# Reordering the work inside one pair of RWKV heads: value products among first corrections, a root and two small groups moved

**Profile.** One profiled execution on the slowest core, in us unless ns is written; L12 is line 12 of the kernel. 1 busy time (PEld: TensorE's weight loads), 2 busy tenths in 40 slices (PEclk: granted clock), 3 DMA queues, 4 the chain that ended last, 5 costly groups with the idle time before them and its releaser, 6 DMA issues.

```text
span 599.4 us, 20193 instructions; the slowest of 8 cores (591.8 to 599.4 us)
## 1 busy us (share of the span) xinstructions
PE 548.8 (92%) x9212; PEld 496.9 (83%) x9212; DVE 263.1 (44%) x812; ACT 163.2 (27%) x411; POOL 1.6 (0%) x6
## 2 busy tenths in 40 slices
PE   4999696999999989899999999999998898878898
PEld 3888585776788877778789999999997798878898
DVE  2666989985667676674432111100005821111000
ACT  4500112115466555635422111100001431111000
POOL 0000000000000000000000000000000000000000
PEclk9999999799999999999999999999999878777788
DMA  8998433031111000000099999998777749999800
GB/s 211 315 317 255 70 71 104 37 114 43 28 18 47 3 5 5 5 4 4 6 291 325 339 342 337 337 320 301 262 267 260 245 153 317 311 306 293 250 11 10
DMA packets 35252, 104.02 MB, mean 174 GB/s; under 512 B 18144, under 2 KB 21568, under 8 KB 24032
## 3 DMA queue, kind: packets, MB, share of 16 engines
q1 hardware_dynamic: 25952, 98.07, 51.3%
q10 hardware_dynamic: 9152, 4.64, 3.5%
q0 software_dynamic: 64, 0.03, 0.0%
HBM read 100.16 MB, written 2.80 MB: 172 GB/s over the span
## 4 chain that ended last, share of the span: by engine, by line
PE 73%; DVE 8%; DMA 7%; issue 4%; ACT 3%; ACTq 2%; SPq 2%; DVEq 0%
PE PS L1089 24%; PE PS L1091 17%; PE PS L518 8%; DMA u_rows<-UF 4%; PE PS L811 3%; ACTq L1276 2%; DMA CS<-in_cst 2%; PE PS L830 2%; PE PS L1024 2%; PE PS L735 2%; PE PS L832 1%; SPq L387 1%; PE PS L592 1%; PE PS L709 1%; PE PS L1103 1%
## 5 line engine op out<-in xcount | busy, mean ns | idle before, releaser
L2269 DVE TENSOR_TENSOR XR<-PS,XR 128x144 f32<-128x144 f32 (+1 forms) x32 | 8.6, 275 | 122.0 <-PE PS L1089 66.9
L2278 DVE SCALAR_TENSOR_TENSOR H<-PS,RSTD 128x144 f32<-128x144 f32 (+1 forms) x64 | 17.6, 275 | 93.5 <-PE PS L1089 49.6
L1574 ACT ACTIVATE H<-H 128x144 f32<-128x144 f32 (+1 forms) x64 | 19.0, 296 | 94.6 <-DVE H L2278 94.5
L518 PE MATMUL PS<-XNB,WB 128*128 128x264 f32 (+1 forms) x192 | 44.2, 383 | 0.0
L518 PEld LDWEIGHTS PS<-XNB,WB 128*128 128x128 f32 x192 | 34.9, 203 | 6.2 <-issue 0.6
L518 PE MATMUL PS<-XNB,WR 128*128 128x264 f32 x128 | 31.9, 401 | 0.0
L1564 ACT ACTIVATE XG<-XR,PR 128x144 f32<-128x144 f32 (+1 forms) x24 | 9.5, 395 | 77.8 <-DVE XR L2269 77.6
L518 PEld LDWEIGHTS PS<-XNB,WR 128*128 128x128 f32 x128 | 24.1, 193 | 4.6 <-DVE Z L1667 0.3
L1425 ACT ACTIVATE TT<-PS 128x512 f32<-128x512 f32 (+1 forms) x40 | 20.4, 553 | 17.1 <-PE PS L832 16.8
L811 PE MATMUL PS<-TT,GM 64*64 64x64 f32 x640 | 23.5, 222 | 1.4 <-DVE TT L2128 1.4
L1091 PE MATMUL PS<-H,RB 128*64 128x80 f32 x448 | 20.7, 266 | 2.7 <-issue 2.7
(11 more groups left out here) (439 smaller groups left out, 1192.3 us busy)
## 6 DMA issues: line engine op xcount, KB each, us to landing
WB<-in_wd SPq DMA_DIRECT2D x24, 1024.0 KB, 8.1
RB<-in_wd SPq DMA_DIRECT2D x24, 1024.0 KB, 8.7
WR<-in_wd SPq DMA_DIRECT2D x12, 1024.0 KB, 8.6
XF<-in_wd SPq DMA_DIRECT2D x12, 1024.0 KB, 10.2
EX<-in_wd SPq DMA_DIRECT2D x6, 1024.0 KB, 7.2
WB<-in_w SPq DMA_DIRECT2D x4, 1024.0 KB, 19.8
XF<-in_xT SPq DMA_DIRECT2D x8, 264.0 KB, 8.2
WR<-in_w SPq DMA_DIRECT2D x2, 1024.0 KB, 12.7
```

The costliest lines, as they stand in the source:

```text
L518: last = mm(out, wt[:, k, wc], XNB[:, k, lo:hi], start=(k == 0), stop=(k == KT - 1))
L1574: fn(H[:, i, 0:n_cols], H[:, i, 0:n_cols], ACT.Square).then_inc(h_ready, 1)
L2278: stt(H[:, i, 0:n_cols], PS[:, bank, 0:n_cols], 0.0, RD[:, 0:n_cols], ALU.max, M).then_inc(tile_evac, 1)
```

**Timings so far.**

| what | value |
|---|---|
| time, median of 3 runs | 594.36 us (593.56 to 602.43) |
| profiled execution: its own time / span of its slowest core | 601.24 us / 599.4 us |
| busy TensorE / VectorE / ScalarE | 548.8 (92%) / 263.1 (44%) / 163.2 (27%) us |
| chain that ended last | PE 73%, DVE 8%, DMA 7%, issue 4%, ACT 3% |
| granted TensorE clock, mean, dies 0 / 1 | 0.957 / 0.945 |
| the four pairs, in the slowest core | from about 160 to about 296 us |
| VectorE in the front of p = 2 | TT of g = 0, 1 from 234.56 for 1.29; XM from 236.04 for 0.42 and from 236.63 for 0.42; GB, GS4, SI and ST4 from 237.27 to 238.37 |
| VectorE in the middle of p = 2 | `kk_scale` 257.08 to 258.59, then `beta`, `kappa`; `ln_mean` of p = 1 starts on TensorE at 258.65, waiting for `kk_scale` |

**Task.**

```python
def step(S, inp):
    r_t, w_t, k_t, v_t, kk_t, b_t = inp
    sa = jnp.einsum('bhvk,bhk->bhv', S, -kk_t)
    S = S * w_t[:, :, None, :] + sa[..., None] * b_t[:, :, None, :] + v_t[..., None] * k_t[:, :, None, :]
    return S, jnp.einsum('bhvk,bhk->bhv', S, r_t)
kk = kk / jnp.maximum(jnp.sqrt(jnp.sum(kk * kk, axis=-1, keepdims=True)), 1e-12)   # kk_root, kk_inverse below
```

**Modification.**

`kk_root(p + 1)` on ScalarE goes behind the copies of level 3. On TensorE `sample_gh(p)` goes behind `level_x(p, 4)`, and `kk_back(p + 1)` behind `level_t(p, 4)`. VectorE's `level_x(p, 4)` goes ahead of `kk_inverse(p + 1)` and `sample_gh(p)`. The first corrections of g = 0 and 1 leave their place ahead of `read_grams` and are issued one by one between the value products of `values_in`. VectorE's order in the front is as it was. The same products are computed.

```diff
@@ values_in, on TensorE
                 for t in range(4):
                     for hh in range(2):
-                        at = P * t + 64 * hh
+                        at, g, u = P * t + 64 * hh, t // 2, 2 * (t % 2) + hh
+                        if t % 2 == 0 and hh == 0:
+                            pe.wait_ge(tt_first, 3 * p + g + 1)
                         for c in range(2):
-                            mm(PS[half(c), 6, at:at + 64], GM[half(c), t // 2, hh, 1, t % 2], TOK[half(c), t, 2, half(hh)],
+                            far = half(1 - c)
+                            mm(PS[half(c), 6, at:at + 64], GM[half(c), g, hh, 1, t % 2], TOK[half(c), t, 2, half(hh)],
                                start=True, stop=True)
+                            last = mm(PS[half(c), BANK[g], 256 + 64 * u:320 + 64 * u], GM[far, g, hh, 0, t % 2], TT[far, g, 1, u],
+                                      start=True, stop=True)
+                    if t % 2 == 1:
+                        last.then_inc(lx_done, 1)
@@ front, on TensorE
                 first_level(p, 1)
-                level_x(p, 0, (0, 1))
                 pe.wait_ge(tok_ready, 5 * p + 5)
                 read_grams(p)
                 values_in(p)
@@ middle, on TensorE
                 level_t(p, 3)
+                level_x(p, 4)
                 sample_gh(p)
-                level_x(p, 4)
+                level_t(p, 4)
                 if nxt:
                     kk_back(p + 1)
-                level_t(p, 4)
@@ tiles, on ScalarE
                     decays(p + 1)
-                    kk_root(p + 1)
                 if prev:
                     state_out(p - 1)
                 level_t(p, 3)
+                if nxt:
+                    kk_root(p + 1)
                 level_t(p, 4)
```

**Effect.** Slower: a run takes 4.6% more time than it did.

The changed kernel takes 624.83 us (median of 6 runs, 619.63 to 628.13), the kernel before 597.13 us in the same comparison (6 runs, 593.56 to 602.43): a ratio of 1.046, 95% interval 1.035 to 1.056. It is slower, far beyond the forecast range. (Medians here are over all runs and the ratios leave disturbed runs out, so the two can differ.) The profiled execution took 619.63 us, its slowest core 617.8 us.

A forecast was written before the change was run, and what follows sets the result against it. The prediction took the pairs' chain through all three compute engines, tied by TensorE's issue order, as the bound. Its terms 1.5 + 0.5 + 0.5 + 1.1 + 1.1 = 4.7 us gave 599 us; it predicted 598.5, range 593.5 to 603.

The forecast's parts named there:

- what is lost there moves the whole later kernel: The pairs' chain through all three compute engines, tied by TensorE's issue order: time lost on it delays everything later.
- The interleaving: On TensorE, 64 first-level instructions take as long as the 32 value instructions alone, 1.15 us; four times 1.15 us go.
- The fronts: Each pair's start: corrections wait for the gate's tanh, masks precede sample's grams; 0, 0.5, 1.5, 0.5 us lost, p = 0 to 3.
- The terms for p = 2: Front of p = 2: tanh end 237.46 + 1.15 + mask 0.42 + 1.10 for GB to ST4 = 240.2, against 238.74 before.
- The middle: Root's load starts behind the copies, so `kk_back` ends later and `kk_scale` comes 1.1 us later in p = 1 and p = 2.
- The opposite case: Whole kernel not slower, about 590 us, if the tanh isn't last in the front and `kk_scale` has slack in the end.

The follow-up runs named there:

- The front's change alone: The kernel before with only value products interleaved with the first corrections; root, sample products and fifth corrections stayed: 614.77 us, ratio 1.029.
- the middle's alone: The kernel before with only `kk_root`, `sample_gh`, `kk_back` and the fifth corrections moved as in the change: 606.92 us, ratio 1.012.

**Why the prediction was wrong.**

**The main cause.** The measured 4.6% (597.13 to 624.83 us) is mostly TensorE's clock. In the four pairs the changed kernel has a granted clock of 0.81 to 0.86, the kernel before 0.96 to 1.00; the levels there are 0.50 and 1.00, that is 1.2 and 2.4 GHz. The stage of the pairs went from 140.7 to 163.0 us in the median of the cores, 22 us, and no more than 6.3 us of that remain when the clock stays up: with the front's waits filled by repeated products the stage took 144.6 us on a core with a clock of 1.00, against 138.3 on such a core before. The kernel's time, that of the slowest core, grew by 27.7 us. Over the timed runs (13 of the kernel before, 6 of the changed one) the median core took 590.7 us before and 614.6 us changed, 24 longer, close to the stage's 22.

**What brought the clock down.** Mostly a wait of 1.55 us in each of the four pairs. In it TensorE is through with the interleaved products (value products and first corrections in turn) and waits while VectorE masks the corrections and then makes the sample's grams. Value products repeated in that wait alone gave a ratio of 1.013 to the kernel before, against 1.046 for the change; products repeated only in the wait ahead of the interleaved products, for the tanh, gave 1.030. Taking the wait away, by letting VectorE make the sample's grams ahead of its masks, gave 1.003 (1.1% by the median of all runs), and as that kernel interleaves just as the change does, at a clock of 0.95 to 0.99, packing the products more tightly isn't by itself the cause. The front's change alone gave 1.029, the middle's alone 1.012 with an interval that includes 1.

The trace of the changed kernel agrees. In 30 of 32 cases (eight cores, four pairs) the clock falls within 3 us of that wait's end, and the stretches that begin there, 3.4 to 23.9 us long, hold 382 of the 444 us that the cores spend at half clock in the stage. The Trainium skill, in "TensorE: Matmul & The Clock Gate", Part 1, says that a hardware monitor sets the array's clock by how busy TensorE has been lately, between 1.2 and 2.4 GHz. These runs agree in that only the two levels appear in the pairs, and that more work in the wait, at an unchanged schedule, brought the higher one back; a stretch in which recorded busy time did not bring it back is shown in the last section.

**The step that failed.** The prediction priced each microsecond of waiting as one microsecond ("what is lost there moves the whole later kernel") and summed to 4.7 us, a range of 593.5 to 603. Without saying so, it took the clock of the pairs, 1.00 on the slowest core, for a constant. It was not one even before: six of that kernel's eight cores spent 6.7 to 10.1 us of the stage at half clock. That idle time in a new place has a second price was not among the ways in which the time could come out otherwise. Across the cores the price is readable: in the changed kernel the core with 44 us at half clock took 158.9 us for the stage, those with 65 us took 166.5, that is a little under 0.4 us lost for each us at half clock. By this estimate the 55 us at half clock in the middle of the cores cost some 20 us, and about 142.5 us of stage would be left at full clock, 4 more than before: the waits themselves cost about what the prediction said, and the clock cost the rest.

**The interleaving.** The prediction held that the first corrections cost no extra time among the value products, as they use the other quadrants of the array. That was right: 64 instructions on all four quadrants took 1.17 us in the front of p = 2, as long as the 32 value instructions alone. The work taken from TensorE was real, but it was taken at a place where VectorE ends the wait.

**The fronts.** The sizes were right. From VectorE's first TT operation of a pair to the sample's value products the way was 3.86 us before in p = 0, 1 and 3 and 4.11 in p = 2, and 3.69, 4.43, 5.85 and 4.56 after, for p = 0 to 3: -0.2, +0.6, +1.7 and +0.7 us, where 0, 0.5, 1.5 and 0.5 were predicted. (The terms for p = 2 add up to 240.1 us and not to the 240.2 of the prediction; it makes no difference.)

**The middle.** The mechanism was right, the size a little small. `ln_mean` waits 1.61 instead of 0.53 us for `kk_scale` in p = 1 and p = 2, 1.1 us more as predicted. At a clock of 1.00 the middle's moves alone lengthen the stage by 2.5 to 3.0 us, where 2.2 were predicted.

**The opposite case.** The prediction's other case, about 590 us because the tanh isn't last or `kk_scale` has slack, did not come: TensorE does wait for both, 3.6 us in all for the tanh and 3.2 us for `kk_scale`.

**What to carry to other kernels.**

In a stage of many small products, don't only add up what a new wait costs the chain. Look also at the granted clock of every core, not of the slowest alone: where some cores already show dips, idle time in a new place can cost several times its length, as the four waits of 1.55 us did here. When products are moved or packed closer on TensorE, look at the order of the engine that answers them; here one move on VectorE, its independent operations ahead of the masks that depend on the moved products, decided between 4.6% and about 1% or less. A test that costs little is to repeat products with the same result in the wait: if the kernel gets faster with more work and its granted clock is higher, the clock is the cause.

**What was not expected of the hardware.**

The clock stays down for long, with TensorE nearly always busy. In the changed kernel, p = 2 (columns: stretch and its length in us; busy us, with instructions, of TensorE's products and weight loads, VectorE, ScalarE and GpSimd; granted clock, DMA share, GB/s):

```profile
240.00:245.00 5.00, 2.02 (x80) 1.87 (x84) 1.90 (x8) 1.69 (x5) 0.00 (x0) 0.81 0.00 0
245.00:250.00 5.00, 4.93 (x124) 4.39 (x124) 2.15 (x8) 2.51 (x6) 0.00 (x0) 0.50 0.03 7
250.00:255.00 5.00, 5.00 (x92) 3.83 (x94) 2.10 (x8) 1.54 (x5) 0.00 (x0) 0.50 0.00 0
255.00:260.00 5.00, 5.00 (x121) 4.57 (x118) 1.62 (x6) 2.54 (x5) 0.00 (x0) 0.50 0.01 3
260.00:265.00 5.00, 5.00 (x82) 3.54 (x86) 2.67 (x5) 2.66 (x7) 0.00 (x0) 0.50 0.02 3
```

After the front with its waits of 2.09 and 1.54 us the clock is 0.50 for twenty microseconds in which products fill 19.9 of 20 us. Being recorded as busy did not bring the clock back here; what would have is not shown by these runs. It is also how waits of 3.6 us in one front could cost so much: the fall outlasts them by far.

Nor does the length of a wait alone decide. In the kernel before, TensorE waits 1.45 us for the root in p = 1 and p = 2, nearly as long as the new wait. On six of the eight cores the clock falls 1.0 to 2.1 us behind each of these waits, but it is back after 3.4 us. One of them, core 0, whose wait ended at 253.09:

```profile
250.00:255.00 5.00, 3.54 (x141) 3.28 (x136) 4.37 (x14) 3.91 (x9) 0.00 (x0) 0.99 0.05 10
255.00:260.00 5.00, 5.00 (x77) 4.22 (x78) 3.33 (x7) 1.47 (x5) 0.00 (x0) 0.67 0.01 3
260.00:265.00 5.00, 4.40 (x150) 3.75 (x150) 4.07 (x15) 1.12 (x3) 0.00 (x0) 1.00 0.02 3
```

Why the clock came back so soon there, and in the changed kernel's p = 2 only after 23.9 us on six of eight cores, stays open.
